# Three megabyte tiles of the seventh pair's weights loaded during the routing, with a SwiGLU that keeps one SBUF buffer

### Which function is being tuned?

```python
def expert_ffn(xb, w_gu, b_gu, w_d, b_d):
    gu = xb @ w_gu + b_gu                      # (rows, 1024) x (1024, 2048)
    gate, up = jnp.split(gu, 2, axis=-1)
    gate = jnp.minimum(gate, SWIGLU_LIMIT)     # 7.0
    up = jnp.clip(up, -SWIGLU_LIMIT, SWIGLU_LIMIT)
    glu = gate * jax.nn.sigmoid(SWIGLU_ALPHA * gate)
    return ((up + 1) * glu) @ w_d + b_d        # (rows, 1024) x (1024, 1024)
```

### What does the change do?

The names of `before.py` are kept; the core of the diff is below. Three tiles of 1 MB of pair 6 (the `unit` tiles) are loaded outside the sequence of numbered loads:

- (expert 1 of the pair, k = 6) into `k_tok` and `rows_512`, issued once `mixed` is set, behind the spares, ahead of load 5;
- (expert 1, k = 7) into `attn` and the first 512 columns of `small`, issued once `gates` is set, ahead of load 8;
- (expert 0, k = 6) into `spare_1024` and the columns of `zone` that were `gate_v`, issued once the spares have been used by TensorE, ahead of load 14.

Quad 3 then loads one 2 MB tile fewer and one tile of 1 MB in place of one of 2 MB; all numbers behind it are lower by one (`GONE`). To free `gate_v` and `sig_v`, SwiGLU works with `hid` alone: the clipped gate goes to `hid`, the up half is clipped in place in PSUM, and the sigmoid is written over the gate in PSUM. TensorE's wait ahead of the bias becomes one for `hid_ready`. In the first quad's second pair the wait for the turned `hid` (`after_turn`) now stands before the clip of the gate. `output_bias` moves to quad 4, and the load of `b_d` waits until the unit tiles have been used. The semaphore of `b_r` is merged with that of `w_r`.

```diff
-BIAS_QUAD = 3
+UNIT_QUAD = 3
+BIAS_QUAD = 4
+GONE = SPARES + 1
+        unit = {(1, 6): [(k_flat, 0, 1536), (rows_512, 1536, 512)],
+                (1, 7): [(attn_flat, 0, 1536), (small_early, 1536, 512)],
+                (0, 6): [(spare_1024, 0, FF), (part(zone, ALLP, 4160, FF), FF, FF)]}
...
 # TensorE, gate_up
-                    pe.wait_ge(sig("up_clipped"), n)
+                    pe.wait_ge(sig("hid_ready"), n)
                     gate_bias(par, range(4))
...
+                        if units and k == 6:
+                            pe.wait_ge(sig("units_landed"), 16 * sum(len(homes) for homes in unit.values()))
...
 # ScalarE
-                nc.scalar.activation(sig_v, gate_v, ACT.Sigmoid, scale=ALPHA).then_inc(sig("sig_ready"), 1)
+                nc.scalar.activation(sig_ps, hid, ACT.Sigmoid, scale=ALPHA).then_inc(sig("sig_ready"), 1)
...
 # VectorE, swiglu
-                V.tensor_scalar(gate_v, ps[:, 0:2, :].rearrange("p a b -> p (a b)"),
-                                LIMIT, None, ALU.min).then_inc(sig("gate_ready"), 1)
                 if after_turn is not None:
                     dve.wait_ge(sig("filled"), after_turn)
-                V.tensor_scalar(hid, ps[:, 2:4, :].rearrange("p a b -> p (a b)"),
-                                LIMIT, -LIMIT, ALU.min, ALU.max).then_inc(sig("up_clipped"), 1)
+                V.tensor_scalar(hid, sig_ps, LIMIT, None, ALU.min).then_inc(sig("gate_ready"), 1)
+                V.tensor_scalar(up_ps, up_ps, LIMIT, -LIMIT, ALU.min, ALU.max).then_inc(sig("up_clipped"), 1)
                 dve.wait_ge(sig("up_clipped"), n + 1)
-                V.scalar_tensor_tensor(out=hid, in0=hid, scalar=1.0, in1=gate_v, op0=ALU.add, op1=ALU.mult)\
+                dve.wait_ge(sig("sig_ready"), n + 1)
+                V.scalar_tensor_tensor(out=hid, in0=up_ps, scalar=1.0, in1=hid, op0=ALU.add, op1=ALU.mult)\
                     .then_inc(sig("up_times_gate"), 1)
                 dve.wait_ge(sig("up_times_gate"), n + 1)
-                dve.wait_ge(sig("sig_ready"), n + 1)
-                V.tensor_tensor(hid, hid, sig_v, ALU.mult).then_inc(sig("hid_ready"), 1)
+                V.tensor_tensor(hid, hid, sig_ps, ALU.mult).then_inc(sig("hid_ready"), 1)
...
 # SyncE, load_expert
                         if i == 5:
                             load_spare(7, 0, 0)
                             load_spare(7, 1, 0)
+                            load_unit(1, 6)
...
+                    if phase_one and number == PLACES:
+                        sp.wait_ge(sig("gates"), 1)
+                        load_unit(1, 7)
...
 # SyncE, load_round, between the second pair's gu tiles and load 14
+                if phase_one:
+                    sp.wait_ge(sig("spares_used"), SPARES)
+                    load_unit(0, 6)
...
 # GpSimd
-            nc.gpsimd.dma_start(b_d_sb, b_d[0]).then_inc(sig("b_d"), 16)
             pool.wait_ge(sig("gla_stored"), 32)
             pool.wait_ge(sig("state_stored"), 16)
+            pool.wait_ge(sig("spares_used"), SPARES + 1)
+            nc.gpsimd.dma_start(b_d_sb, b_d[0]).then_inc(sig("b_d"), 16)
```

More of the change, by code:

```diff
@@ L330, in arrived, with gate_up_done, down_done, expert_load @@
             eng.wait_ge(landed[landing[item][0]], landing[item][1])
[L334 to L342, removed]
+        def gate_up_done(n, first, gone):
+            return n * 12 + (8 if first else 4) - gone
+        def down_done(n, last, gone):
+            return n * 12 + (12 if last else 20) - gone
+        def expert_load(kind, i, q, par, edge, gone):
             at_ = 12 * par + ((i if edge else i - 4) if kind == "gu" else (8 + i if edge else 16 + i))
-            at_ -= 0 if kind == "gu" and edge and isinstance(q, int) and q + par == 0 else SPARES
+            at_ -= 0 if kind == "gu" and edge and isinstance(q, int) and q + par == 0 else gone
             slot = EXPERT_SLOTS[at_ % PLACES]
@@ L1010, in gather_half, with expert_slot, gate_up @@
                     ins.then_inc(sig("filled"), 1)
-            def expert_slot(kind, i, q, par, edge):
-                _, slot, value = expert_load(kind, i, q, par, edge)
+            def expert_slot(kind, i, q, par, edge, gone):
+                _, slot, value = expert_load(kind, i, q, par, edge, gone)
                 pe.wait_ge(landed[slot], value)
                 return places[slot]
-            def gate_up(q, par, edge, cold, half_by_half=False, between=None, by_tile=False):
+            def gate_up(q, par, edge, cold, gone, half_by_half=False, between=None, by_tile=False, units=False):
                 n = q * 2 + par
@@ L1044, in gate_up @@
                             if not by_tile and k % 2 == 1 and c == 3:
-                                ins.then_inc(sig("slots_used"), 1)
+                                ins.then_inc(sig("spares_used" if units and (j, k) in unit else "slots_used"), 1)
                     if by_tile:
@@ L1093, in turn_put, with down @@
                     ins.then_inc(sig("filled"), 1)
-            def down(q, par, edge, cold, rnd=0, in_rows=False):
+            def down(q, par, edge, cold, gone, rnd=0, in_rows=False):
                 n = q * 2 + par
@@ L1103, in down @@
                         pe.wait_ge(sig("read"), q * 10 + (5 + (4 if in_rows else 2) * par + s))
-                        slots = [expert_load("dn", 2 * s + j, q, par, edge)[1] for j in range(2)]
+                        slots = [expert_load("dn", 2 * s + j, q, par, edge, gone)[1] for j in range(2)]
                         w = [places[slot][:, 0:4096].rearrange("p (k c) -> p k c", k=4) for slot in slots]
@@ L1220, in combine, with quad @@
                     ins.then_inc(sig("summed"), 1)
-            def quad(q, first, cold, bias=False):
+            def quad(q, first, cold, gone, bias=False, units=False):
                 if bias:
                     output_bias(q)
-                gate_up(q, 0, first, cold, by_tile=first)
+                gate_up(q, 0, first, cold, SPARES if units else gone, by_tile=first, units=units)
                 if first:
@@ L1251, in one_round @@
                     gather(q, True)
[L1252 to L1255, removed]
+                gone = SPARES if cold else GONE
+                quad(q, True, cold, gone)
+                with pe.Fori(1, UNIT_QUAD) as i:
+                    quad(q + i, False, False, gone)
+                quad(q + UNIT_QUAD, False, False, GONE, units=cold)
+                quad(q + BIAS_QUAD, False, False, GONE, bias=cold)
                 with pe.Fori(BIAS_QUAD + 1, QUADS - 1) as i:
-                    quad(q + i, False, False)
+                    quad(q + i, False, False, GONE)
                 last_quad(rnd, q + (QUADS - 1))
@@ L1578, in one_round @@
                     take_gathered(q)
-                quad(q, True)
-                with act.Fori(1, QUADS - 1) as i:
-                    quad(q + i, False)
+                gone = SPARES if isinstance(rnd, int) else GONE
+                quad(q, True, gone)
+                with act.Fori(1, UNIT_QUAD) as i:
+                    quad(q + i, False, gone)
+                with act.Fori(UNIT_QUAD, QUADS - 1) as i:
+                    quad(q + i, False, GONE)
                 last_quad(rnd, q + (QUADS - 1))
@@ L2178, in last_quad, with quad @@
                 last_swiglu(rnd, q)
-            def quad(q, qq, first, cold):
-                swiglu(q, 0, first)
+            def quad(q, qq, first, cold, gone, units=False):
+                swiglu(q, 0, first, gone, units=units)
                 if cold:
@@ L2192, in quad @@
                     dve.wait_ge(sig("added"), KT)
-                swiglu(q, 1, False, q * 10 + 6 if first else None)
+                swiglu(q, 1, False, gone, q * 10 + 6 if first else None)
                 set_rows(qq + 1)
@@ L2371, in load_spare, with load_unit, load_expert @@
                     .then_inc(sig("spares_landed"), 16)
[L2373 removed]
+            def load_unit(j, k):
+                for home, c0, width in unit[j, k]:
+                    sp.dma_start(home[:, 0:width], gu[4 * UNIT_QUAD + j, k // 2, :, k % 2, c0:c0 + width])\
+                        .then_inc(sig("units_landed"), 16)
+            def load_expert(kind, q, qq, par, edge, gone, phase_one=False, by_tile=False, units=False):
                 for i in range(8 if kind == "gu" else 4):
[L2376 removed]
+                    number, slot, _ = expert_load(kind, i, q, par, edge, gone)
+                    if units and i == 7:
+                        continue
                     if phase_one and edge:
```

157 lines of the change are left out of this document (88 added, 69 removed).

### What does the profiler show before the change?

One profiled execution on the slowest core, in us unless ns is written; L12 is line 12 of the kernel. 1 busy time (PEld: TensorE's weight loads), 2 busy tenths in 40 slices (PEclk: granted clock), 3 DMA queues, 4 the chain that ended last, 5 costly groups with the idle time before them and its releaser, 6 DMA issues.

```text
span 1253.9 us, 15278 instructions
## 1 busy us (share of the span) xinstructions
PE 1163.7 (93%) x6018; PEld 585.4 (47%) x6018; DVE 329.7 (26%) x605; ACT 175.6 (14%) x345; POOL 48.2 (4%) x95
## 2 busy tenths in 40 slices
PE   7999999999999999889899989898898889899987
PEld 4788756678543443424243434334242424243333
DVE  3289975533221031011111110201021011102132
ACT  3133232100211100200020011002000200020102
POOL 1032122000000000000000000000000000000000
PEclk9999999999999999999999999999999999999998
DMA  9998999996899999999999999999999999999993
GB/s 340 357 369 308 377 352 374 407 397 264 350 387 430 426 428 428 430 428 428 428 430 427 428 426 430 427 428 427 429 428 429 428 430 428 429 428 429 420 416 150
DMA packets 70948, 500.66 MB, mean 399 GB/s; under 512 B 8969, under 2 KB 11091, under 8 KB 41964
## 3 DMA queue, kind: packets, MB, share of 16 engines
q1 hardware_dynamic: 64096, 478.38, 92.5%
q0 software_dynamic: 6576, 21.42, 4.7%
q10 hardware_dynamic: 220, 0.09, 0.0%
HBM read 496.48 MB, written 3.38 MB: 399 GB/s over the span
## 4 chain that ended last, share of the span: by engine, by line
PE 67%; DMA 26%; DVE 2%; ACT 2%; issue 2%; SPq 0%; DVEq 0%
DMA ring<-in_w_d 23%; PE ps L1042 21%; PE ps L1115 12%; PE ps L507 12%; PE ps L1218 4%; PE ps L991 4%; DMA ring<-in_w_gu 3%; PE ps L412 2%; PE ps L855 2%; PE ps L909 2%; PE ps L941 1%; PE ps L464 1%; ACT oT L1513 1%; PE ps L1007 1%; PE ps L439 1%
## 5 line engine op out<-in xcount | busy, mean ns | idle before, releaser
L1042 PE MATMUL ps<-ring,zone 128*64 128x512 f32 x1520 | 425.0, 596 | 6.2 <-DMA ring<-in_w_gu 5.0
L1115 PE MATMUL ps<-ring,oT 128*64 128x512 f32 x768 | 236.9, 619 | 37.1 <-DMA ring<-in_w_d 21.1
L1042 PEld LDWEIGHTS ps<-ring,zone 128*64 128x64 f32 x1520 | 134.8, 137 | 228.8 <-issue 225.5
L2112 DVE TENSOR_SCALAR zone<-ps 128x1024 f32<-128x1024 f32 x15 | 18.4, 1224 | 516.6 <-PE ps L1042 516.5
L507 PE MATMUL ps<-early,ring 128*128 128x264 f32 x640 | 150.7, 392 | 2.0 <-DVE early L1673 1.4
L1115 PEld LDWEIGHTS ps<-ring,oT 128*64 128x64 f32 x768 | 72.8, 142 | 155.1 <-issue 128.2
L507 PEld LDWEIGHTS ps<-early,ring 128*128 128x128 f32 x640 | 120.6, 192 | 31.0 <-issue 8.9
L1042 PE MATMUL ps<-zone 128*64 128x512 f32 x272 | 111.2, 600 | 7.3 <-DMA ring<-in_w_gu 7.3
L1042 PE MATMUL ps<-early,zone 128*64 128x512 f32 x240 | 98.9, 593 | 0.0
L1503 ACT ACTIVATE attn<-zone 128x1024 f32<-128x1024 f32 x15 | 15.9, 1057 | 453.3 <-DVE zone L2112 453.2
L1042 PEld LDWEIGHTS ps<-zone 128*64 128x64 f32 x272 | 33.9, 138 | 80.1 <-issue 70.8
(11 more groups left out here) (392 smaller groups left out, 941.4 us busy)
## 6 DMA issues: line engine op xcount, KB each, us to landing
ring<-in_w_gu SPq DMA_DIRECT2D x95, 2048.0 KB, 27.1
ring<-in_w_d SPq DMA_DIRECT2D x45, 2048.0 KB, 23.2
zone<-in_w_gu SPq DMA_DIRECT2D x16, 2048.0 KB, 27.0
early<-in_w_gu SPq DMA_DIRECT2D x15, 2048.0 KB, 29.5
ring<-in_w_ada SPq DMA_DIRECT2D x12, 2048.0 KB, 13.6
ring<-in_w_in SPq DMA_DIRECT2D x18, 1024.0 KB, 12.8
early<-in_w_d SPq DMA_DIRECT2D x8, 2048.0 KB, 23.9
zone<-in_w_d SPq DMA_DIRECT2D x7, 2048.0 KB, 22.3
```

What stands on the lines that cost most here:

```text
L1042: ins = pe.matmul(ps[64 * j:64 * j + CAP, c, :], xg[:, k, 2 * par + j, :], rows, start=False, stop=(k == KT - 1), skip_group_check=True)
L1115: ins = pe.matmul(ps[64 * j:64 * j + CAP, 4 + c, :], hidT[:, k, j * CAP:(j + 1) * CAP], w[j][:, kk, c * 512:(c + 1) * 512], start=(k == 0) ...
L2112: V.tensor_scalar(gate_v, ps[:, 0:2, :].rearrange("p a b -> p (a b)"), LIMIT, None, ALU.min).then_inc(sig("gate_ready"), 1)
```

### What were the times without the change?

| | us |
|---|---|
| median of 3 runs | 1256.72 |
| lowest and highest | 1252.82, 1257.25 |
| the profiled execution's own time | 1255.53 |
| its span | 1253.9 |
| TensorE busy | 1163.7 (93%) |
| VectorE busy | 329.7 (26%) |
| ScalarE busy | 175.6 (14%) |

### Did it help?

New time over old: 1.0031, so close to no change.

The changed kernel takes 1258.17 us in the median (1253.24 to 1264.79, 19 runs), the kernel before beside it 1254.66 us (19 runs): ratio 1.0031, 95% interval 1.0019 to 1.0042. A second series, timed beside some of the experiments, gave 1256.49 us against 1253.79, ratio 1.0016 (1.0002 to 1.0029). The time stays within the 0.5% that were called no change, on the slow side, as forecast. The profiled execution has a span of 1257.2 us against 1253.9.

What follows compares the result with a forecast made beforehand. Bound by DMA bytes and when continuous traffic begins: -7.35 (tiles) + 6.5 (stall) + 1.7 (clock) + 0.3 (`b_d`) = +1.15 us on the profiled 1255.53, 1256.7; 1257.9 on the median's base; stated 1257 us, range 1251 to 1261.5.

Steps and rivals of the forecast that it cites:

- What bounds the kernel: Experts are bound by weight bytes at 428 GB/s; continuous traffic begins once load 14, waiting on tile 6, is issued.
- The stall: First quad, before pair 1's bias: TensorE waits for hid_ready until 366.5 us, a stall of 6.5 us.
- The clock behind it: Bias and tile 6 after the stall run partly at 1.2 GHz: 1.7 us taken, bounds 0 to 4.7.
- the dip in the earlier trace rows: In down of pair 4, clock granted from 614 to 618 us was 0.60 of full; the 1.7 us came from it.
- The tiles: Three unit tiles travel in idle DMA time before load 14, taking 7.35 us of bytes from quad 3.
- quad 3 passes the bytes on: TensorE's 10.7 us of weight waits and the load backlog let quad 3 pass on the full 7.35 us.
- the sign named for it: TensorE's waits for weights in the quad from about 700 us fall from 10.7 to about 3 us.
- `b_d`: Its 128 KB load moves from idle time into saturated traffic: +0.3 us.
- The sum: Tiles -7.35, stall +6.5, clock +1.7 and b_d +0.3 give +1.15 us.
- The stall that costs nothing: Rival: traffic is bridged over the first quad's wait, leaving 1249.2 us; 12%.
- the longer low clock: Rival: low clock holds through tile 6 and the next two tiles, +8.2 us, 1263.7 us; 9%.
- Quad 3: Rival: TensorE limits quads 3 and 4, the saved 7.35 us go into later holes, 1264.0 us; 6%.

Runs made afterwards that it cites:

- with the sigmoid moved: Changed kernel with ScalarE's sigmoid of pair 0 moved ahead of take_half(1): 1249.38 us, ratio 0.9972 to the kernel before; second series 1247.84 us, 0.9955.
- pair 0 in SBUF: Changed kernel with only pair 0's SwiGLU done in SBUF and TensorE waiting for up_clipped: 1248.99 us against 1253.19 before, ratio 0.9957.
- all nine kernels with the late `b_d`: Profiled executions of the changed kernel, its repeat and its variants, including those without unit loads; spans 1246.7 to 1257.4 us.
- the four with the early one: Profiled kernel before and its variants with the sigmoid moved, only the wait changed, or only the new SwiGLU; spans 1253.9 to 1262.7 us.
- the wait alone: Kernel before with one line changed, TensorE waiting for hid_ready in place of up_clipped: 1262.13 us against 1253.19, ratio 1.0073.
- without the loads: Three unit loads left out: changed kernel 1257.82 us, ratio 1.0032 to the kernel before; with pair 0 also kept in SBUF 1248.25 us, 0.9958.
- changed again: The changed kernel measured again, unaltered, beside other experiments: 1256.49 us, ratio 1.0016 to the kernel before.
- sigmoid first: Changed kernel with pair 0's sigmoid ahead of take_half(1) on ScalarE, first series: 1249.38 us, ratio 0.9972 to the kernel before.
- 14 matmuls in it: Changed kernel with 14 matmuls of unused result ahead of TensorE's wait in the first quad: 1255.94 us against 1253.61 before, ratio 1.0013.
- The plan for 28 matmuls: Changed kernel with 28 matmuls of unused result ahead of TensorE's wait in the first quad: 1259.23 us against 1253.79 before, ratio 1.0042.

### Why was the prediction right?

**What bounds the kernel.** Holds. In every trace the traffic stays at 426 to 428 GB/s in each of the long stretches from 380 to 1180 us other than 600 to 700, and the span follows the issue of load 14.

**The stall.** Forecast 6.5 us with `hid_ready` at 366.5; measured 6.47 us, with VectorE's last operation ending at 366.7. The order on ScalarE, read from the earlier trace rows, was most of it: with the sigmoid moved 5.19 of the 6.47 us go.

**The clock behind it.** The mechanism was right, the size was not. 1.7 us were taken from the dip in the earlier trace rows; bias and tile 6 lost 0.91 + 1.91 = 2.8 us, inside the bounds of 0 to 4.7. This is the term of the sum that was most mis-sized. It isn't one number either: in the second profiled execution of the changed kernel the stall was again 6.47 us and the loss 0.9 + 1.3 = 2.2 us. Load 14 came 9.5 us late, not 8.2; 1.1 us of the difference are the clock, 0.18 us this execution was already behind at the gather.

**The tiles.** All three found idle time, as reckoned; the first hole is 6.4 us wide for a forecast of 5.8. That quad 3 passes the bytes on was right, but the sign named for it was wrong. TensorE's waits for weights were to fall from 10.7 us to about 3; in the same window, 699 to 817 us, they are 5.4 + 2.4 = 7.8:

```profile
PE ps L1130 <- DMA ring<-in_w_d: 5.4, 2, 2.7
PE ps L1057 <- DMA zone<-in_w_gu: 2.4, 1, 2.4
```

In the window from 650 to 760 us they even rise, from 6.0 to 8.9 us. The waits in one window say how far TensorE lags behind the landings, not only how much is loaded. What was saved shows in the times at which the pairs' biases start. Those of pairs 2 and 3 come 9.5 us later than before (422.8 against 413.3, 474.3 against 464.8), that of pair 4 8.0 us (531.6 against 523.7), and that of pair 10, behind the quads that change, 3.4 us (879.5 against 876.1).

**`b_d`.** Forecast 0.3 us. It is issued at 678.40 us, inside the saturated traffic, and lands 7.0 us later:

```profile
678.40 0.50 POOL L2580 DMA_DIRECT2D k_tok<-in_b_d  x1 [388.22 <-PE ps L1057]
...
600.00:700.00 100.00, 92.56 (x448) 1.00 1.01 424
682.00:684.00 2.00, 2.00 (x12) 1.00 1.01 295
684.00:686.00 2.00, 0.95 (x6) 1.00 0.98 385
...
q1 hardware_dynamic: 203, 2.98, 95.9%
q0 software_dynamic: 48, 0.13, 5.4%
```

Just ahead of its landing, from 682 to 686 us, the traffic drops to 295 and 385 GB/s, while the DMA share stays at 1.01 and 0.98, so the engines aren't idle. The last two lines are the queues from 680 to 688 us (packets, MB, share): the weights' queue, q1, moves 2.98 MB where 428 GB/s for 8 us would be 3.42, which is 1.0 us less; `b_d`'s own 0.13 MB are 0.3 us of it. With pair 0 in SBUF `b_d` is issued at 672.19, and the dip stands at 676 to 680 us (324 and 401 GB/s). From 600 to 700 us all nine kernels with the late `b_d` move 424 to 426 GB/s, the four with the early one 427 to 429. So the dip goes with `b_d`, also where the unit tiles aren't loaded; but no run moves `b_d` alone.

**The sum.** With the measured terms: -7.35 + 6.5 + 2.8 + 1.0 = +2.95 us; the two series gave +3.9 and +2.0 us. The forecast was +1.15, so the mechanism holds and the size of the difference was too small. That the absolute figure came out closer, 1257.0 us against 1258.17, is partly luck: it was built on one execution of 1255.53 us, while the kernel before had 1254.66 us in the series.

**The rivals.** The stall that costs nothing is out by the wait alone. Of the longer low clock only a mild form is there, the missing 1.1 us: it ended inside tile 6, and the next tile took 3.60 us as before. Quad 3 and the hidden tiles are settled by the kernels with pair 0 in SBUF and without the loads.

### What carries over to other kernels?

When a change frees memory by reusing a buffer in place, find the one call in which the next writer follows at once: a wait that is hidden fourteen times can stand on the path at the one place where the pipeline starts. Price such a wait by the whole program order of every engine in its chain, not by the operations named in it; here four fifths of it (5.19 of 6.47 us) were ScalarE's earlier duties and a table load. And before dropping a change whose gain and loss cancel, look whether the loss has its own remedy: moving one activation kept the gain of the tiles.

### What did the hardware show that was not expected?

After the same kind of stall the clock cost 1.7 us in one kernel (wait alone, a stall of 5.24 us: bias and tile 6 took 2.01 and 4.46 us), and 2.8 us in others (stalls of 6.46 and 6.47 us: 2.02 and 5.51 to 5.58). The same kernel with the same stall can differ too: changed again had 6.47 us, then 2.02 and 4.92, a loss of 2.2 us. Why is open. In the 363 to 368 stretch of the changed kernel the granted clock is 0.50, the 1.2 GHz level, and from 368 to 376 it is 0.72. A stall of 1.28 us (sigmoid first) and one of 0.30 us (14 matmuls in it) left it at 1.00.

A float32 matmul of 512 columns is two records in the trace and takes 0.44 us at the full clock: 14 of them stand as x28 and last 6.23 us. The plan for 28 matmuls had taken a matmul's time for half of what it is.

Where the 128 KB of `b_d` landed in the saturated stream, the weights lost 1.0 us of bytes, of which its own are 0.3. That the rest is its doing too is argued from the place of the dip.
